# GpSimd low parts as two 512-column operations, PSUM operands on VectorE, four late staging buffers and a new order in a hybrid attention/SSD layer

## The diff under test

GpSimd makes each low part from the fourth unit on as two operations of 512 columns in place of one of 1024. y, attention's output and the merge keep their intermediate results in PSUM, so each of VectorE's products there has an operand in PSUM; the state's share of y now announces its own end. Four more staging buffers, in parts of X that have no reader any more, are used late. The second channel tile's opening becomes one 512-column piece for the later tokens (A1b) and one for the earlier (A1a), in place of four of 256. The order of the steps, of the opening's ScalarE and VectorE work, and the set of tail units whose low part VectorE makes are new.

```diff
--- before.py
+++ after.py
@@ -44,6 +44,7 @@
 
 
 TAIL_STAGE, TAIL_SPLIT = 2, NK // 2
+LATE_STAGE = 4
 TAIL_AHEAD = 1
 WARM_UP = (3, 3)
 
@@ -91,37 +92,37 @@
 
 
 STEPS = """
-W1 XT0 W3 XT1 W1 W1 W1 W1 W2 A0z XT2 XT3 A1z CONV0 XT4 A1y XT5 XT6 A0y A0x XT7 A1x A0w SILU0 CONV1 A1w DT own TR0
-SILU1 own own own DTT C0 C1 C2 KPREP
-A2a C3 CS CST own own TR1 A2b
-A3a CCONV CONV2 own SILU2 own A3b CSILU CSB0 own TR2 own DECMIN0 CONV3 DECEXP0 own own KT
-A4a CONV4 CSB1 A4b own SILU3 ST0 own CB0 own SILU4 TR3 QSQ own QPREP own
-A5a A5b own TR4 own DECMIN1 own CONV5 SILU5 DECMUL0
-A6a ST1 A6b TR5 own own CONV6 LOADGA Y0 own
-A7a QT A7b YT0 CB1 CONV7 own own own SILU6 SC0
-A8a A8b TR6 DECEXP1 CONV8
-A9a SILU7 own own TR7 A9b PT0 own own YSQ0 ST2 CONV9 own DECMUL1 SILU8 PV0
-A10a SILU9 CSB2 TR8 A10b CONV10 TR9 own own own CONV11
-A11a A11b ST3 SILU10 own SILU11 Y1 own
-A12a TR10 A12b CONV12 own own SC1 own SILU12 own
-A13a TR11 A13b TR12
-A14a DECMIN2 PT1 own PV1 YT1 CONV13 YSQ1 own A14b CB2 own own SILU13 OT
-A15a CONV14 ST4 SILU14 DECEXP2 own TR13 A15b CSB3 own TR14 CONV15 own DECMUL2
-A16a ST5 DECMIN3 own Y2 SILU15 A16b DECEXP3 own YT2 own CB3 own CONV16
-A17a TR15 SILU16 A17b CONV17 TR16 DECMUL3 SILU17 own
-A18a A18b TR17 CONV18 YSQ2 own own own SILU18
-A19a CONV19 LOADGB A19b ST6 own TR18 ssd0 ssd0 SILU19 ssd0 own ssd1 TR19 own own own ST7 ssd0 GATEB Y3 ssd0 ssd1 YT3
-ssd0 ssd1 YSQ3 ssd1 RMS MERGE0 ssd0 ssd0 ssd1 ssd1 MT0 MERGE1 ssd1 ssd1 LOADX out0 out1 MT1 out0 out1 out0 out0 out1
+XT0 W1 W1 W2 XT1 W1 W1 W1 CONV0 W3 W1 W1 A0z XT2 XT3 XT4 A0y XT5 SILU0 CONV1 A1b XT6 XT7 A0x A0w
+A1a own own TR0 own own SILU1 DT C0 DTT C1 C2 C3 KPREP
+A2a CS own CST own own TR1 CSB0 A2b KT CONV2 own SILU2 own
+A3a A3b CCONV CSB1 CSILU CONV3 own TR2 DECMIN0 own own DECEXP0 CONV4
+A4a A4b SILU3 own own CB0 ST0 SILU4 QSQ own own QPREP
+A5a A5b TR3 own own own TR4 own CONV5 DECMUL0 SILU5
+A6a LOADGA ST1 A6b TR5 CONV6 own own Y0 DECMIN1 own own
+A7a QT A7b CONV7 own CB1 YT0 SILU6 own
+A8a SC0 A8b TR6 DECEXP1
+A9a CONV8 SILU7 own own YSQ0 TR7 DECMUL1 A9b CONV9 PT0 own own SILU8 ST2 own CSB2 PV0
+A10a SILU9 TR8 A10b CONV10 own SILU10 TR9
+A11a A11b own own ST3 CONV11 own own Y1 SILU11
+A12a A12b TR10 CONV12 own own SC1 own own
+A13a TR11 SILU12 A13b own TR12
+A14a PT1 own PV1 YT1 YSQ1 CONV13 A14b CB2 ST4 CONV14 DECMIN2 own SILU13 OT own
+A15a SILU14 DECEXP2 TR13 own CSB3 A15b own TR14 own
+A16a CONV15 DECMUL2 DECMIN3 ST5 own SILU15 Y2 A16b DECEXP3 YT2 own own own CB3
+A17a CONV16 TR15 SILU16 A17b TR16 CONV17 SILU17 own
+A18a A18b LOADGB TR17 YSQ2 CONV18 own own DECMUL3 own
+A19a SILU18 CONV19 A19b ST6 own SILU19 TR18 ssd0 own ssd0 ssd1 TR19 own ssd0 ssd0 ST7 own own GATEB Y3 ssd1 ssd0 YT3
+YSQ3 ssd0 ssd1 ssd0 RMS MERGE0 LOADX ssd0 ssd1 ssd1 MT0 ssd1 ssd1 MERGE1 ssd1 out0 MT1 out1 out1 out0 out0 out0 out1
 out1
 """
 
 
 
-LOADS_START = "x0 x1 w0 x2 x3 w1 x4 x5 x6 x7 w2"
-
-SCALAR_START = "root0 root1 x0 w0 x1 gain root2 root3 w1 root4 x2 x3 root5 root6 x4 x5 root7 dt x6 x7 w2 w3"
-
-VECTOR_START = "norm0 norm1 x0 x1 norm2 norm3 w1 norm4 x2 x3 norm5 norm6 x4 x5 norm7 x6 x7"
+LOADS_START = "x0 x1 w0 x2 x3 x4 w1 x5 x6 x7 w2"
+
+SCALAR_START = "root0 root1 x0 w0 gain x1 root2 root3 root4 x2 x3 root5 x4 w1 w2 dt root6 root7 x5 x6 x7 w3"
+
+VECTOR_START = "norm0 norm1 x0 x1 norm2 norm3 norm4 x2 x3 norm5 w1 x4 norm6 norm7 x5 x6 x7"
 UNITS_START = SCALAR_START.count("w")
 GAIN_FROM_BANK = 2
 HALF_TILES = 2
@@ -164,14 +165,15 @@
 UNITS = len(UNIT_STEPS)
 UNIT_OF_A = {a: UNIT_OF[LAST_OF_A[a]] for a in range(NA)}
 TAIL = UNIT_OF[("U", "ssd0", 0)]
-
-
-def slots(first, more, since):
-
-
-    last, at, before = [-1] * (first + more), [], []
+LATE = UNIT_OF[("U", "gb", NK // 2 + (LATE_STAGE - 1) // 2)] + SPLIT + STAGE + TAIL_STAGE + 1
+
+
+def slots(first, *later):
+
+
+    last, at, before = [-1] * (first + sum(more for more, _ in later)), [], []
     for w in range(UNITS):
-        n = first + (more if w >= since else 0)
+        n = first + sum(more for more, since in later if w >= since)
         slot = min(range(n), key=lambda i: last[i])
         at.append(slot)
         before.append(last[slot] if last[slot] >= 0 else None)
@@ -179,8 +181,8 @@
     return at, before
 
 
-STAGE_SLOT, STAGE_BEFORE = slots(STAGE, TAIL_STAGE, TAIL)
-SPLIT_SLOT, SPLIT_BEFORE = slots(SPLIT, TAIL_SPLIT, TAIL + SPLIT)
+STAGE_SLOT, STAGE_BEFORE = slots(STAGE, (TAIL_STAGE, TAIL), (LATE_STAGE, LATE))
+SPLIT_SLOT, SPLIT_BEFORE = slots(SPLIT, (TAIL_SPLIT, TAIL + SPLIT))
 
 
 def preparations():
@@ -192,7 +194,8 @@
         upto = min(n + 2, w + ahead + 1, UNITS)
         split[w] = list(range(n, upto))
         n = max(n, upto)
-        upto = min(w + SPLIT + STAGE + 1 + (TAIL_STAGE if w + SPLIT + STAGE >= TAIL else 0), UNITS)
+        ahead = w + SPLIT + STAGE
+        upto = min(ahead + 1 + (TAIL_STAGE if ahead >= TAIL else 0) + (LATE_STAGE if ahead >= LATE else 0), UNITS)
         load[w] = list(range(m, upto))
         m = max(m, upto)
     assert n == m == UNITS
@@ -201,8 +204,8 @@
 
 SPLIT_AT, LOAD_AT = preparations()
 
-VECTOR_UNITS = {5: 0, 6: 0, 8: 2, 9: 6, 10: 6, 11: 6, 12: 6, 14: 9, 15: 9,
-                17: 12, 18: 12, 19: 14, 20: 14, 21: 14, 22: 19, 23: 19, 24: 19, 25: 21}
+VECTOR_UNITS = {4: 0, 5: 1, 8: 4, 9: 5, 10: 7, 11: 7, 12: 8, 14: 9, 15: 9,
+                17: 14, 19: 14, 20: 15, 21: 15, 22: 19, 23: 19, 24: 21, 25: 21, 26: 21, 27: 21}
 
 
 BANK_USE = {"DT": (0, 1), "DTT": (0,), "CS": (1,), "CST": (0,), "TR": (0, 1), "CB": (1,), "QT": (0, 1), "KT": (0,),
@@ -253,6 +256,8 @@
             b, e = CONST_AT[name]
             return cst[:, b + lo:(e if hi is None else b + hi)]
 
+        with nc.sbuf_tensor("sb_late", [P, 2, NK, T], f32) as late:
+            pass
         X = sbuf("X", [P, 2, NK, T], f32r)
         w_stage = sbuf("w_stage", [P, STAGE, 1024])
         w_split = sbuf("w_split", [P, SPLIT, 2, 1024], f32r)
@@ -317,7 +322,7 @@
         q_cos_t, q_sin_t, k_cos_t, k_sin_t = rope[:, 0], rope[:, 1], rope[:, 2:4], rope[:, 4:6]
 
 
-        w_in = sems(*[f"w_in{i}" for i in range(STAGE + TAIL_STAGE)])
+        w_in = sems(*[f"w_in{i}" for i in range(STAGE + TAIL_STAGE + LATE_STAGE)])
         (w_high, w_low_pool, w_low_dve, unit_done) = sems(
             "w_high", "w_low_pool", "w_low_dve", "unit_done")
 
@@ -340,8 +345,8 @@
         (conv_tap, conv_done, silu_done, tr_done, b_hi, xd_ready) = sems(
             "conv_tap", "conv_done", "silu_done", "tr_done", "b_hi", "xd_ready")
 
-        (x_last_ready, c_done, craw_ready, c_conv, c_ready, cb_done, dec_min, dec_exp, dec_ready, st_done, y_done, gated, y_sq, yt_done, yt_hi, yt_lo) = sems(
-            "x_last_ready", "c_done", "craw_ready", "c_conv", "c_ready", "cb_done", "dec_min", "dec_exp", "dec_ready", "st_done", "y_done", "gated",
+        (x_last_ready, c_done, craw_ready, c_conv, c_ready, cb_done, dec_min, dec_exp, dec_ready, st_done, y_state_done, y_done, gated, y_sq, yt_done, yt_hi, yt_lo) = sems(
+            "x_last_ready", "c_done", "craw_ready", "c_conv", "c_ready", "cb_done", "dec_min", "dec_exp", "dec_ready", "st_done", "y_state_done", "y_done", "gated",
             "y_sq", "yt_done", "yt_hi", "yt_lo")
 
         (own_taken, kv_ready, q_ready, k_sq, k_sums, k_rt, k_ready, q_sq, q_sums, q_rt, qr_ready, rope_ready, qt_done, kt_done) = sems(
@@ -364,7 +369,21 @@
         def raw_weights(w):
 
             n = STAGE_SLOT[w]
-            return w_stage[:, n, :] if n < STAGE else (flat(kv[:]), ga[:])[n - STAGE]
+            if n < STAGE:
+                return w_stage[:, n, :]
+            n -= STAGE
+            if n < TAIL_STAGE:
+                return (flat(kv[:]), ga[:])[n]
+            n -= TAIL_STAGE
+            return late[:, n % 2, late_part(n), :]
+
+        def late_part(n):
+
+            return NK // 2 + n // 2
+
+        def x_part_read(k):
+
+            return max(UNIT_OF_A[NA - 1], UNIT_OF[("U", "gb", k)]) + 1
 
         def weights(w, part):
 
@@ -412,8 +431,10 @@
                     wait_rest(sp, STAGE_BEFORE[w])
                 elif STAGE_SLOT[w] == STAGE:
                     sp.wait_ge(pv_done, 2)
-                elif STAGE_SLOT[w] > STAGE:
+                elif STAGE_SLOT[w] == STAGE + 1:
                     sp.wait_ge(own_taken, OWN_GROUPS.index("ap") + 1)
+                elif STAGE_SLOT[w] > STAGE + 1:
+                    sp.wait_ge(unit_done, x_part_read(late_part(STAGE_SLOT[w] - STAGE - TAIL_STAGE)))
                 sp.dma_start(raw_weights(w), a["w_units"][w]).then_inc(w_in[STAGE_SLOT[w]], 16)
 
             for kind, n in words(LOADS_START):
@@ -459,7 +480,9 @@
                     pool.wait_ge(w0_half_high, 1)
                     split_low(nc.gpsimd, w, slice(0, HALF)).then_inc(w0_half_low, 1)
                 pool.wait_ge(w_high, w + 1)
-                split_low(nc.gpsimd, w, slice(HALF if w == 0 else 0, 1024)).then_inc(w_low_pool, 1)
+                if w > 2:
+                    split_low(nc.gpsimd, w, slice(0, HALF))
```

(34 more changed lines are left out.)

## What the kernel has to compute

```python
h = rms_norm(x, norm_gain)                       # x: (1, 1024, 1024) float32
proj = h @ w_in                                  # columns: q | k | v | z_a | z_s | xBC | dt | gates
q, k, v, z_a, z_s, xbc, dt_raw, gate_pre = split(proj)
o_a = window_attention(q, k, v, q_gain, k_gain, sinks)      # banded, 16 heads of 64, rope, sinks
branch_a = (o_a * silu(z_a)) @ w_attn_proj
y_s = ssd_mixer(xbc, dt_raw, conv_w, conv_b, dt_bias, a_log, d_skip)   # conv of width 4, silu, scan
y_s = rms_norm(y_s * silu(z_s), ssd_norm_gain)
branch_b = y_s @ w_ssd_proj
g_a, g_b = split(sigmoid(gate_pre + b_gate))
out = x + (g_a * branch_a + g_b * branch_b) @ w_out
```

## Baseline

| | |
|---|---|
| time, median of 3 runs | 461.72 us (460.01 to 463.03) |
| profiled execution, its own time | 459.28 us |
| its span, slowest core (core 7) | 457.5 us |
| spans of the eight cores | 450.0 to 457.5 us |
| mean granted clock of the cores | 0.993 (core 7) to 1.000 |
| TensorE busy | 443.0 us (97%) |
| TensorE weight load busy | 371.1 us (81%) |
| VectorE busy | 256.9 us (56%) |
| ScalarE busy | 263.7 us (58%) |
| GpSimd busy | 210.8 us (46%) |

### One profiled run, no edit

How to read it: one execution, slowest core, us unless ns; L and a number is a source line. 1 busy time by engine, 2 the same in 40 slices (tenths; PEclk the granted TensorE clock), 3 DMA queues, 4 the chain that set the end, 5 groups by cost and what they waited for, 6 DMA issues and landing times.

```text
span 457.5 us, 6222 instructions; the slowest of 8 cores (450.0 to 457.5 us)
## 1 busy us (share of the span) xinstructions
PE 443.0 (97%) x2395; PEld 371.1 (81%) x2395; DVE 256.9 (56%) x346; ACT 263.7 (58%) x385; POOL 210.8 (46%) x99
## 2 busy tenths in 40 slices
PE   8999999999989989999999999999999999998996
PEld 4899888888778868888888888888888888876786
DVE  3773529742638835536255435454472567288793
ACT  4955774455773551568734627656735846366762
POOL 0207760646668544634705726637263626571304
PEclk9999999999999989999999999999999999998999
DMA  7932941338273425232431523224161433548583
GB/s 217 332 118 74 297 138 47 93 95 185 97 235 136 131 92 183 71 115 78 159 131 47 183 94 135 97 92 147 38 227 49 144 133 139 183 158 282 217 274 127
DMA packets 18655, 66.22 MB, mean 145 GB/s; under 512 B 2081, under 2 KB 2625, under 8 KB 18626
## 3 DMA queue, kind: packets, MB, share of 16 engines
q1 hardware_dynamic: 18432, 65.74, 44.4%
q10 hardware_dynamic: 194, 0.09, 0.1%
HBM read 65.28 MB, written 0.54 MB: 144 GB/s over the span
## 4 chain that ended last, share of the span: by engine, by line
PE 69%; DVE 9%; ACT 8%; DMA 5%; issue 4%; POOL 3%; SPq 0%; DVEq 0%; ACTq 0%
PE F L1029 38%; PE O L1036 13%; PE R L1043 5%; POOL sb_w_split L376 3%; PE R L1147 3%; DVE sb_cv L762 2%; DMA sb_dec<-cs_d 2%; ACT sb_w_split L507 2%; PE O L1131 2%; PE R L1096 2%; PE F L1036 2%; PE R L1156 2%; DMA sb_w_stage<-w_units 1%; DMA sb_ga<-w_units 1%; DVE sb_w_split L376 1%
## 5 line engine op out<-in xcount | busy, mean ns | idle before, releaser
L376 POOL TENSOR_TENSOR sb_w_split<-sb_w_stage,sb_w_split 128x1024 fp32r<-128x1024 f32 (+1 forms) x79 | 188.1, 2395 | 208.8 <-ACT sb_w_split L507 197.7
L1029 PE MATMUL F<-sb_X,sb_w_split 128*128 128x512 f32 (+1 forms) x1056 | 226.9, 372 | 0.3 <-POOL sb_w_split L376 0.2
L1029 PEld LDWEIGHTS F<-sb_X,sb_w_split 128*128 128x128 f32 x1056 | 184.2, 188 | 34.5 <-POOL sb_w_split L376 1.1
L507 ACT ACTIVATE sb_w_split<-sb_w_stage 128x1024 fp32r<-128x1024 f32 x84 | 88.0, 1057 | 70.0 <-PE F L1029 42.9
L762 DVE SCALAR_TENSOR_TENSOR sb_cv<-F,sb_cst,sb_cv 128x1023 f32<-128x1023 f32 (+2 forms) x60 | 76.9, 1282 | 62.2 <-ACT sb_cv L581 60.0
L1036 PE MATMUL O<-sb_w_split,sb_X 128*128 128x512 f32 x318 | 80.0, 400 | 0.6 <-ACTq L690 0.6
L1036 PEld LDWEIGHTS O<-sb_w_split,sb_X 128*128 128x128 f32 x318 | 58.9, 191 | 12.6 <-issue 1.2
L859 DVE TENSOR_TENSOR R<-R,sb_ddt 128x512 f32<-128x512 f32 (+1 forms) x32 | 18.5, 625 | 31.2 <-PE R L1043 31.2
L609 ACT ACTIVATE sb_xd<-R 128x512 fp32r<-128x512 f32 (+1 forms) x32 | 16.9, 540 | 25.7 <-DVE R L859 22.4
L581 ACT ACTIVATE sb_cv<-F,sb_cst 128x1024 f32<-128x1024 f32 x20 | 22.2, 1109 | 14.2 <-PE F L1029 14.2
L867 DVE TENSOR_TENSOR sb_xd<-R,sb_xd 128x512 fp32r<-128x512 f32 (+1 forms) x32 | 20.0, 624 | 12.8 <-ACT sb_xd L609 8.7
(11 more groups left out here) (220 smaller groups left out, 454.6 us busy)
## 6 DMA issues: line engine op xcount, KB each, us to landing
sb_w_stage<-w_units SPq DMA_DIRECT2D x92, 512.0 KB, 4.1
sb_kv<-w_units SPq DMA_DIRECT2D x6, 512.0 KB, 4.8
sb_ga<-w_units SPq DMA_DIRECT2D x6, 512.0 KB, 5.1
sb_early<-x SPq DMA_DIRECT2D x4, 512.0 KB, 8.5
sb_dec<-cs_d SPq DMA_DIRECT2D x4, 512.0 KB, 6.4
sb_cv<-x SPq DMA_DIRECT2D x3, 512.0 KB, 12.4
sb_dec<-x SPq DMA_DIRECT2D x2, 512.0 KB, 14.2
sb_early<-c_w SPq DMA_DIRECT2D x2, 512.0 KB, 6.3
```

The costliest lines, as they stand in the source:

```text
L376: return eng.tensor_tensor(weights(w, 1)[:, at], raw_weights(w)[:, at], weights(w, 0)[:, at].bitcast(f32), ALU.subtract)
L507: nc.scalar.activation(weights(w, 0), raw_weights(w), ACT.Copy).then_inc(w_high, 1)
L1029: last = nc.tensor.matmul(bank, weights(w, wp)[:, k * P:(k + 1) * P], X[:, xp, k, tokens], start=(k == 0 and wp == 0 and xp == 0), stop=(k ...
```

## Timing with the edit

New time over old: 0.9933, so faster.

The changed kernel took 460.48 us (median of 21 executions, 456.84 at best), the kernel before 463.03 us (21 executions, 459.09 at best) beside it. The ratio is 0.9933, with a 95% interval of 0.9906 to 0.9960: faster by 0.67%, half of the 1.30% that was forecast. In some executions of either kernel the cores of a pair or a die run at a lower clock all through; the ratios and their intervals leave those out, while the medians hold them, so that the two medians alone would give 0.9945.

What follows compares the result with a forecast made beforehand. TensorE, busy 97% of the span, was taken as the bound, with its stalls and the lower clock after them winnable. Of about 8 us at stake about 6 were expected back: 461.7 - 6 = 455.7 us, range 449.5 to 462.0.

Steps and rivals of the forecast that it cites:

- The stalls are what can be won: TensorE's stalls on core 7, at 150 to 165 and 406 to 421 us, and the lower clock after: about 8 us.
- Of the 8 us at stake I expect about 6 back: Sum over core 7's two stall places and the low clock after them: about 6 of 8 us won, giving 455.7 us.
- Such a wait should shrink: VectorE's q preparation before the first stall: up to about 1.1 us less per long operation, some 2 to 3 us.
- The PSUM operands: In y, attention's output and the merge: they take these short stretches out of waits for GpSimd; no size given.
- The late buffers: Near the end: four more staging buffers let weights arrive earlier; no size given.
- The rival, a new stall that lowers the clock after it: New order delays a conversion or low part elsewhere; TensorE waits 2 to 4 us, clock drops; 467 us, slower chance 0.11.

## Afterwards

### Why the prediction was half right

The main cause of the outcome has two sides. The new order together with the four late staging buffers takes waits of TensorE out of every core (in the traces it is idle for 10.7 to 14.5 us a core before the change and for 6.9 to 9.8 us after it), which is worth 1.0% to 1.7% where no pair of cores is held at a low clock: these two alone took 452.98 us against 457.70 us for the kernel before (0.9875), the change without the shorter GpSimd operations 451.93 against 457.99 us (0.9903), and the whole change took 451.76 and 452.96 us against 459.95 us in a later measurement. In the executions of the result, cores 6 and 7 gave much of this back: in the one that was traced they were granted 0.81 of TensorE's clock in five stretches, some 76 us in all, and core 7 ended 9.1 us behind core 5 and 7.2 us behind the slowest of cores 0 to 5. The slowest core counts, so 0.67% was left.

- **The stalls are what can be won: right.** The forecast was built on TensorE's idle time of 4 us at 150 to 165 and 406 to 416 us on core 7, and on the low clock after it. This idle time is 0 in the changed kernel. The size came out too where the clock stayed whole: 6 us were forecast, and 460.0 - 452.4 = 7.6 us were measured between the kernels in the later measurement, in two executions in which no core was held. In part that is luck: the one saving that the forecast worked out for a part of the change, 2 to 3 us from shorter GpSimd operations, is not needed for it. Part of the gain is in the spread: in the kernel before another core is the slowest from one execution to the next, so that there the slowest core took 458.2 us where the median core took 453.5 (medians over its 13 executions); in the two of the changed kernel they took 450.2 and 447.8 us.
- **"Of the 8 us at stake I expect about 6 back": this step failed**, because the sum took the clock as the trace of before showed it, low after a pause and whole otherwise, and put nothing down for a low clock without a pause. In the changed kernel it was low in stretches in which TensorE never paused. The price can be read: 24 matmuls took 6.30 us on core 7 and 5.48 us on core 5, and by that an estimate for 76 us of such stretches is 76 - 76 x 5.48 / 6.30 = 9.9 us, near the 9.0 us by which core 7 lagged at the last state product. The page TensorE: Matmul & The Clock Gate of the Trainium skill (Part 1, Seeing it yourself) tells of a peak-current limiter that takes the clock of a whole die to 13/16. The 0.81 agrees with that figure; the whole die does not, since cores 4 and 5 had 1.00 while 6 and 7 had 0.81, and here the measurement decides.
- **What brings the low clock on is open.** It is not the program alone: the changed kernel ran cores 6 and 7 at 1.000 in the later measurement, on chip 0, and with the blocks of tokens handed out the other way round every core had 0.992 or more on chip 4. Nor is a low clock on these two cores the changed kernel's alone: in one execution of the kernel before on chip 4 they had 0.966 and 0.965 (484.29 us, with cores 2 to 5 at 0.906 to 0.937). It may be the chip, or the chip together with the unbroken matmuls. Whether the kernel before was held beside the result is not shown either: its one trace, of an execution of 459.28 us that is not among the 21, has these two cores at 0.996 and 0.993, and the clocks of the 21 are not known. They took 459.09 us at best, where the best on each of the four chips of the later runs was 455.66 to 456.69 us, so the kernel before may have lost time there too. A comparison of reversed and straight blocks on a chip that shows the low clock was not made.
- **"Such a wait should shrink" because GpSimd's operations are shorter: true, and no gain came of it.** The wait is VectorE's, for a GpSimd operation that is under way when q is prepared. With the old order and all the other parts of the change, three products of q took 2.35, 2.20 and 1.23 us where they had taken 1.23, 3.30 and 3.30; the second is shorter by the 1.1 us that was forecast. But the time was 0.9995 of the kernel before (0.9943 to 1.0047), and TensorE's idle time stayed at 10.6 to 14.8 us a core. With the new order and operations of 1024 columns the product took 1.23 us, and the kernel kept its gain (0.9903). The order moved the products to a moment when GpSimd is idle. That VectorE waits out a GpSimd operation at all agrees with the page SBUF — State Buffer of the Trainium skill (Who interferes with whom): a VectorE instruction with two SBUF inputs contends with a GpSimd instruction that reads SBUF; here 3.30 against 1.23 us.
- **The PSUM operands, which were to take short stretches out of such waits, are not needed for the gain:** without them and without the shorter operations the new order and the late buffers reach 0.9875. What they are worth by themselves is not shown.
- **The late buffers were a half-sentence in the forecast, without a size, and the gain needs them.** Without them the change is 1.0040 of the kernel before: the last weight load goes out at 437.6 instead of 429.4 us, and TensorE stands for 1.8 + 4.1 us before the last output units. The order without them gave 0.9969 (0.9935 to 1.0003). What the order wins by 412 us is lost again at the end unless the loads run further ahead.
- **The rival, a new stall that lowers the clock after it, did occur, small.** In the new opening TensorE is idle for 30.00 - 28.59 = 1.4 us between 20 and 50 us on core 7, where it was busy throughout before, and its clock is 0.50 (1.2 GHz) from 23 to 26 us.

### What to carry to other kernels

Before stalls are summed, ask what the time is made of when they are gone: the slowest of eight cores, at the clock that it is granted then. Read span and clock of every core, and time the change again, on other chips, if cores differ. When a new order wins time in the middle, follow it to the end: the loads must be able to run ahead by as much, or the tail takes it back.

### What was not expected of the hardware

TensorE's granted clock fell to 0.81 on cores 6 and 7 in the same stretches (48 to 62 us among them), while the engine was busy throughout and the neighbours of the same die had 1.00. This is neither 1.2 nor 2.4 GHz. Other cores of that trace had it for less long, and again in pairs: cores 0 and 1 from 432 to 438 us, cores 2 and 3 from 57 to 60 and from 433 to 440 us. At 0.81 a stream of 512-column matmuls ran 15% longer (6.30 against 5.48 us for 24), less than the 23% that the clock alone would give.
